# Partition sums of the second modulation in four 32-row strips

**Profile.** The page is one execution under the profiler, slowest core; times in us unless marked ns, Lnnn a source line. Parts: engine busy times, 40 slices in busy tenths (PEclk is TensorE's granted clock), DMA queues, the critical chain, the costliest instruction groups (busy, mean ns, idle before and its releaser), DMA issues. The chain is left out here.

```text
span 1423.7 us, 14250 instructions; the slowest of 8 cores (1397.8 to 1423.7 us)
## 1 busy us (share of the span) xinstructions
PE 883.0 (62%) x4506; PEld 606.8 (43%) x4506; DVE 772.6 (54%) x1013; ACT 299.6 (21%) x482; POOL 457.6 (32%) x414
## 2 busy tenths in 40 slices
PE   0588989898988878999887999987310000000005
PEld 0134767665766657887465788623100000000001
DVE  4233656746857752652216200023498897777786
ACT  4211534443433331222213221211000000000001
POOL 0000335416434440321100000000457687787630
PEclk9677888888999989999979999998755555555555
DMA  8999788758678643642678367499999999999994
GB/s 268 325 341 299 225 273 271 272 163 309 224 228 251 227 145 101 236 128 87 212 230 293 134 223 264 154 329 347 331 344 342 335 341 336 343 337 338 341 335 152
DMA packets 82297, 371.44 MB, mean 261 GB/s; under 512 B 10264, under 2 KB 17240, under 8 KB 56688
## 3 DMA queue, kind: packets, MB, share of 16 engines
q1 hardware_dynamic: 60304, 228.41, 49.2%
q0 software_dynamic: 18432, 134.23, 27.5%
q10 hardware_dynamic: 3488, 7.90, 1.4%
HBM read 360.51 MB, written 9.99 MB: 260 GB/s over the span
## 5 line engine op out<-in xcount | busy, mean ns | idle before, releaser
L1561 POOL DMA_INDIRECT ring<-in_u,expert x64 | 115.9, 1811 | 361.4 <-PE p_rows L1632 295.0
L1681 PE MATMUL p_rows<-x_own,twice_identity 64*64 64x512 f32 x8 | 7.8, 1080 | 355.7 <-DVE h L1813 355.7
L145 PE MATMUL p_unit<-h_hi,unit_high 128*128 128x512 f32 x384 | 173.5, 452 | 5.1 <-PEq L479 4.5
L1778 DVE SCALAR_TENSOR_TENSOR mod_scale<-ring,h 128x2048 f32<-128x2048 f32 x64 | 146.7, 2292 | 33.8 <-DMA ring<-in_u,expert 29.1
L1561 POOL DMA_INDIRECT ring<-in_v,expert x64 | 145.9, 2279 | 49.5 <-issue 18.8
L146 PE MATMUL p_unit<-h_lo,unit_high 128*128 128x512 f32 x384 | 159.8, 416 | 0.0
L147 PE MATMUL p_unit<-h_hi,unit_low 128*128 128x512 f32 x384 | 159.6, 416 | 0.0
L1681 PEld LDWEIGHTS p_rows<-x_own,twice_identity 64*64 64x64 f32 x8 | 1.1, 203 | 361.2 <-issue 361.2
L202 DVE SCALAR_TENSOR_TENSOR mod_acc<-ada,c_act,mod_acc 128x1024 f32<-128x1024 f32 x90 | 131.6, 1462 | 24.1 <-DMA ada<-in_w_ada 18.3
L121 DVE TENSOR_TENSOR unit_low<-unit_raw,unit_high 128x1024 fp32r<-128x1024 f32 x48 | 65.3, 1361 | 87.1 <-ACT unit_high L113 86.7
L145 PEld LDWEIGHTS p_unit<-h_hi,unit_high 128*128 128x128 f32 x384 | 79.3, 206 | 63.3 <-issue 49.2
(11 more groups left out here) (315 smaller groups left out, 1743.0 us busy)
## 6 DMA issues: line engine op xcount, KB each, us to landing
ada<-in_w_ada SPq DMA_DIRECT2D x96, 512.0 KB, 6.5
ada_stage<-in_w_ada SPq DMA_DIRECT2D x32, 1024.0 KB, 16.4
unit_raw<-in_w_head SPq DMA_DIRECT2D x48, 512.0 KB, 8.3
light<-in_w_light SPq DMA_DIRECT2D x32, 512.0 KB, 8.0
value_weights<-in_w_iv SPq DMA_DIRECT2D x32, 512.0 KB, 5.9
ring<-in_w_out SPq DMA_DIRECT2D x16, 1024.0 KB, 10.9
ring<-in_w_query SPq DMA_DIRECT2D x16, 1024.0 KB, 30.5
kept_ht<-turned_tokens ACTq DMA_DIRECT2D x16, 384.0 KB, 5.0
```

What stands on the lines that cost most here:

```text
L145: mm(dst, hi[:, w], tok(k.h_hi, kt), start=kt == 0, stop=False)
L1561: nc.gpsimd.indirect_dma_start(ring[row_place(n)][:], None, dram[table], bass.IndirectOffsetOnAxis(expert[:, pick:pick + 1], 0)).then_inc( ...
L1778: v.scalar_tensor_tensor(products[:], ring[row_place(pick)][:], 1.0, h2[:], ALU.mult, ALU.mult, accum_out=pre[:, pick:pick + 1]).then_inc( ...
```

**Starting point.**

| | before |
|---|---|
| median of 3 runs | 1429.49 us (1425.18 to 1432.04) |
| profiled execution, span of the slowest core | 1423.7 us |
| spans of the eight cores | 1397.8 to 1423.7 us |
| TensorE (PE) busy | 883.0 us, 62% |
| VectorE (DVE) busy | 772.6 us, 54% |
| ScalarE (ACT) busy | 299.6 us, 21% |
| GpSimd (POOL) busy | 457.6 us, 32% |
| DMA | 371.44 MB, mean 261 GB/s |

**Computes.**

```python
sh1, sc1, g1, sh2, sc2, g2 = jnp.split(c_act @ w_ada[l] + b_ada[l], 6, axis=-1)
...
x = x + g1 * (jnp.concatenate([hg_lat, da_lat], axis=-1) @ w_out[l])
x = x + g2 * peer(rmsnorm(x, norm2_g[l]) * (1.0 + sc2) + sh2, ...)
```

**Modification.** The two one-row products of a group become four products of 256 columns. Each has 32 columns of ones as its weights, and writes 32 equal rows in its own quarter of the bank's partitions. All four are issued in the step of the former first half. One ScalarE copy of 128 x 256 takes the bank, and one store takes rows 0, 32, 64 and 96 of it as 1024 consecutive values.

```diff
+STRIP = WIDE // 4
     def summed_at(self, b):
         j, s = divmod(b, len(self.pattern))
-        half = s - (len(self.pattern) - 2)
-        return [(j, half)] if j < self.groups and half >= 0 else []
+        return [j] if j < self.groups and s == len(self.pattern) - 2 else []
...
             if j:
-                dve.wait_ge(z["mod_sum"], 2 * j)
+                dve.wait_ge(z["mod_sum"], j)
...
-    def store(self, nc, act, dram, z, bank, read, mrow, j, half):
-        done = 2 * j + half
-        act.wait_ge(z["mod_sum"], done + 1)
-        if done:
-            act.wait_ge(z["mod_stored"], 16 * done)
-        nc.scalar.activation(mrow[:], bank[0:1, :], ACT.Copy).then_inc(read, 1)
+    def sum(self, nc, k, z, bank, acc):
+        for q in range(4):
+            last = nc.tensor.matmul(bank[32 * q:32 * q + 32, 0:STRIP], k.ones[:, 0:32], acc[:, q * STRIP:(q + 1) * STRIP], start=True, stop=True)
+        last.then_inc(z["mod_sum"], 1)
+
+    def store(self, nc, act, dram, z, bank, read, seen, mrow, j):
+        act.wait_ge(z["mod_sum"], j + 1)
+        if j:
+            act.wait_ge(z["mod_stored"], 16 * j)
+        nc.scalar.activation(mrow[:], bank[:, 0:STRIP], ACT.Copy).then_inc(read, 1)
+        act.wait_ge(read, seen)
+        lo = (self.first + j) * WIDE
+        act.dma_start(dram["mod2"][0, lo:lo + WIDE].rearrange("(q n) -> q n", q=4), mrow[0:P:32, :]).then_inc(z["mod_stored"], 16)
...
-        acc, mrow = sb("mod2_acc", [P, WIDE]), sb("mod2_row", [1, 512])
+        acc, mrow = sb("mod2_acc", [P, WIDE]), sb("mod2_row", [P, STRIP])
...
-            def mod2_sum(j, half):
+            def mod2_sum(j):
                 pe.wait_ge(z["acc"], 17 * j + 17)
-                pe.wait_ge(z["t_read"], turned_before("sum", j, half))
-                mm(T[0:1, :], k.ones[:, 0:1], acc[:, half * 512:(half + 1) * 512], start=True, stop=True).then_inc(z["mod_sum"], 1)
+                pe.wait_ge(z["t_read"], turned_before("sum", j))
+                wide.sum(nc, k, z, T, acc)
```

More of the change, by code:

```diff
@@ L473 @@
 FOLD_AT = {b + 1: l // 8 for b in range(GATE_STEPS) for l in lights_at(b) if l % 8 == 7}
-TURNED = [event for b in range(GATE_STEPS) for event in [("fold", FOLD_AT.get(b))] * (b in FOLD_AT) + [("sum",) + s for s in WIDE_GATES.summed_at(b)]]
+TURNED = [event for b in range(GATE_STEPS) for event in [("fold", FOLD_AT.get(b))] * (b in FOLD_AT) + [("sum", j) for j in WIDE_GATES.summed_at(b)]]
 def gates_and_weights(nc, k, dram):
@@ L539, in _ @@
             sp.wait_ge(z["turned_out"], 16 * KT)
-            sp.wait_ge(z["mod_stored"], 16 * 2 * wide.groups)
+            sp.wait_ge(z["mod_stored"], 16 * wide.groups)
         @block.gpsimd
@@ L675, in folded @@
                     a(raw_part[:], part, ACT.Copy).then_inc(z["t_read"], 1)
[L677 to L681, removed]
             for b in range(GATE_STEPS):
@@ L705, in _ @@
                     folded(FOLD_AT[b])
-                for j, half in wide.summed_at(b):
-                    mod2_row(j, half)
+                for j in wide.summed_at(b):
+                    wide.store(nc, act, dram, z, T, z["t_read"], turned_before("sum", j) + 1, mrow, j)
                 if o == 3:
@@ L874, in _ @@
                     fold(FOLD_AT[b])
-                for j, half in wide.summed_at(b):
-                    mod2_sum(j, half)
+                for j in wide.summed_at(b):
+                    mod2_sum(j)
                 if o == 5:
@@ L944, in keys_and_weights @@
         pt, own = sb("attention_weights", [P, SHARE]), sb("h_own_b", [P, KT, OWN])
-        st, acc, bias, mrow = [sb(f"ada2_{s}b", [P, WIDE]) for s in range(3)], sb("mod2_acc_b", [P, WIDE]), sb("mod2_bias_b", [1, WIDE]), sb("mod2_row_b", [1, 512])
+        st, acc, bias, mrow = [sb(f"ada2_{s}b", [P, WIDE]) for s in range(3)], sb("mod2_acc_b", [P, WIDE]), sb("mod2_bias_b", [1, WIDE]), sb("mod2_row_b", [P, STRIP])
         qa, dan, S, R, T, M = k.da_query, k.da_gain, k.S, k.R, k.T, k.M
@@ L1056, in gate_rows @@
                 a(k.gate_rows[:, g], M[:], ACT.Copy).then_inc(z["m_read"], 1)
[L1058 to L1062, removed]
             act.sem_inc(z["key_out"], 1)
@@ L1084, in _ @@
                     keep_weights(ROTATED_AT[b - 2])
-                for j, half in wide.summed_at(b):
-                    mod2_row(j, half)
+                for j in wide.summed_at(b):
+                    wide.store(nc, act, dram, z, M, z["m_read"], j + 1, mrow, j)
                 for l in GATE_LIGHTS_AT.get(b, ()):
@@ L1185, in turned, with mod2_sum @@
                 last.then_inc(z["pt"], 1)
-            def mod2_sum(j, half):
+            def mod2_sum(j):
                 pe.wait_ge(z["acc"], 17 * j + 17)
-                pe.wait_ge(z["m_read"], 2 * j + half)
-                mm(M[0:1, :], k.ones[:, 0:1], acc[:, half * 512:(half + 1) * 512], start=True, stop=True).then_inc(z["mod_sum"], 1)
+                pe.wait_ge(z["m_read"], j)
+                wide.sum(nc, k, z, M, acc)
             def gate_light(l):
@@ L1196, in gate_light @@
                 if l % 8 == 0:
-                    pe.wait_ge(z["m_read"], 2 * wide.groups + l // 8)
+                    pe.wait_ge(z["m_read"], wide.groups + l // 8)
                 for t in range(2):
@@ L1247, in weighted_sums @@
         st = [nc.alloc_sbuf_tensor_at(f"ada2_{s}c", [P, WIDE], F32, offset=late + (s + 1) * 4 * WIDE) for s in range(4)]
-        wacc, mrow = sb("mod2_acc_c", [P, WIDE]), sb("mod2_row_c", [1, 512])
+        wacc, mrow = sb("mod2_acc_c", [P, WIDE]), sb("mod2_row_c", [P, STRIP])
         Z = [k.psum_a[:, s * 512:(s + 1) * 512] for s in range(2)]
@@ L1304, in take_rows @@
                 a(rows[:], acc, ACT.Copy).then_inc(z["rows"], 1)
[L1306 to L1310, removed]
             for i in range(SLOTS):
@@ L1337, in _ @@
                     a(rs[:], rs[:], ACT.Exp, scale=-0.5).then_inc(z["rs"], 1)
-                for j, half in wide.summed_at(i):
-                    mod2_row(j, half)
+                for j in wide.summed_at(i):
+                    wide.store(nc, act, dram, z, W, z["w_read"], j + 1, mrow, j)
             take_rows(1)
@@ L1408, in fold_gates, with mod2_sum @@
                 last.then_inc(z["part"], 1)
-            def mod2_sum(j, half):
+            def mod2_sum(j):
                 pe.wait_ge(z["acc"], 17 * j + 17)
-                if 2 * j + half:
-                    pe.wait_ge(z["w_read"], 2 * j + half)
-                mm(W[0:1, :], k.ones[:, 0:1], wacc[:, half * 512:(half + 1) * 512], start=True, stop=True).then_inc(z["mod_sum"], 1)
+                if j:
+                    pe.wait_ge(z["w_read"], j)
+                wide.sum(nc, k, z, W, wacc)
             for i in range(SLOTS):
                 weighted(i)
-                for j, half in wide.summed_at(i):
-                    mod2_sum(j, half)
+                for j in wide.summed_at(i):
+                    mod2_sum(j)
                 if i == 1:
```

**Effect.** Change in run time: -0.94%.

The changed kernel took 1415.65 us (median of 5 runs) against 1428.2 us before (5 runs): ratio 0.9906, 95% interval 0.988 to 0.9933, so 10 to 17 us shorter. Measured once more beside the experiments it stood at 0.9928 (0.9899 to 0.9957). I had forecast 1424 us, 5.5 us of gain; about twice that came, and the median lies close to the lower end of the forecast range (1415 us).

The account below looks back on a forecast made before the run. TensorE was taken to set the pace, though not alone. Of 7 to 12 us saved in the sums, about 3.5 us arrives fully and a third of the rest, about 5.5 us in all: 1424 us, between 1415 and 1433 us.

Parts of the forecast that it names:

- 5.5 us of gain: Whole kernel: about 3.5 us arriving late in full, plus a third of the remaining TensorE saving, giving 1424 us.
- TensorE sets the pace, though not alone: Gate stage, 200 to 560 us: TensorE busy 316.60 of 360 us, idle rest owed in good part to VectorE.
- Four 32-column strips cost about 0.6 us a group: Partition sums: four strips at once take about 0.6 us, two at a time 1.2 us.
- 7 to 12 us had been forecast: TensorE's saving in the partition sums: 0.9 to 1.5 us a group, 7 to 12 us over eight groups.
- The price of the old sums, 2.1 us a group: Two one-row products of a group: 1.14 and 0.95 us from start to next start, so 2.1 us.
- Part of what is gained ahead of the sixth group's wait for VectorE is given back in that wait: Gate stage before the sixth group's sum: TensorE's gain partly lost waiting for VectorE; a third counted as arriving.
- About 3.5 us behind the last wait should arrive: One product after the sixth group's wait and one group in each of two later stages: about 3.5 us arrives.
- The merging takes a copy, a store and a wait from ScalarE, mostly beside the path: ScalarE loses a 0.587 us copy and a store a group, and waits of 4.5 and 3.3 us once each.
- The way to the other side: Strips run serially, 2.4 us or more a group, TensorE waits for ScalarE's bank read: 1433 us; slower by over 0.5%: 0.10.
- The tail keeps its length: End of the kernel, bounded by expert transfers: starts earlier and keeps its length.

**Why the prediction found only half of the gain.**

The measured gain of 10 to 17 us has two causes. The larger is that a group's sum was merged into one step. With that alone, and TensorE spending as long in the sums as before (20.1 us against 19.1), the kernel was 0.43% faster than before (0.25 to 0.61%), 6 us. The other is the shorter sums. With them alone, still in two steps, it was 0.28% faster (0.09 to 0.47%), 4 us. Added up they give 0.71%; the changed kernel was faster by 0.94% and by 0.72% in its two sets. The 5.5 us that I forecast were for the shorter sums, and that part was about right in size. The 6 us of the merging are what the forecast lacked.

Point by point:

- TensorE sets the pace, though not alone: right. Four 32-column strips cost about 0.6 us a group: right, 0.57 us where the clock was at its upper level, and 1.01 us at the lower one. The sums took 19.1 us before (mean over the cores) and 6.3 us after, 12.8 us less; 7 to 12 us had been forecast. The price of the old sums, 2.1 us a group, was read from one group at the upper clock level. A sum behind a wait runs at the lower one, 1.87 us for a product of 1.02, and the mean was 2.4 us a group.
- Part of what is gained ahead of the sixth group's wait for VectorE is given back in that wait: right for the shorter sums, and more fully than I said; I counted a third of it as arriving. With products that can't overlap put back into the first five groups alone, 8.9 us more in the sums, the kernel stood at 0.9918 of before, beside 0.9928 of the changed kernel. With strips alone the gate stage kept its length (467.3 against 468.1 us), and TensorE idled 6.4 us more. The merging is not given back there, as VectorE itself came sooner: by the means over the cores it ended its sixth group 434.4 us after the first projection product before, 435.4 us with strips in two steps, and 425.2 to 429.3 us in the four executions with one step.
- About 3.5 us behind the last wait should arrive: right as far as it can be told. From the key stage to the output projection 358.2 us became 354.6 and 356.1 us in the two profiled executions of the changed kernel, though strips in two steps, with sums as short, showed 357.4 us.
- The merging takes a copy, a store and a wait from ScalarE, mostly beside the path: this is the step that failed. The merging was priced at nothing, and it was worth 6 us. At about 290 us the second half of the second group's sum fell in the same step as the turning of own rows into the same bank (the fold), and two engines lost time there. TensorE stood 2.8 us on all eight cores until ScalarE had read the fold, then needed 1.74 us to the next product where 0.95 is usual, and was still at half the clock at 295 us on the core looked at. ScalarE then stood 2.2 us for that sum, copied and stored it, and so came late to its next split of weights, for which VectorE waits. From ScalarE's copy just ahead of the fold to that split it took 7.2 us before and 3.9 us in every kernel with one step, and with that VectorE began its third group 3.3 us sooner. The wait of TensorE stood in the view of the line that I read, one row under the 20.4 us for VectorE:

```profile
  ACT part_raw L675: 2.8, 1
```

  The two projection units around this place took 53.2 us before and 46.4 and 46.2 us after; 48.1 us with one step and full-width products; 50.9 us with strips in two steps.
- The way to the other side, strips one behind another and TensorE standing for ScalarE's read of the bank at the earlier sum, came true in neither part. The earlier sum lies ahead of the fold, so that the bank was free. Full-width products one behind another did cost what I had feared for it, 2.5 us a group (20.1 us over eight), but with the merging that kernel was still faster than before.
- The tail keeps its length: within about 2 us. From the first product with `w_out` to the end it was 503.9 us before and 506.1 and 505.3 us after.

What stays open is how the 6 us of the merging divide between TensorE's 2.8 us and ScalarE's late split, which are one chain in every kernel measured. With only the order of sum and fold turned round in the kernel before, the ratio was 0.9973 (0.9944 to 1.0001). In place of the 2.8 us the fold then waited 1.1 to 1.3 us for ScalarE's copy of the sum, and ScalarE's split came after 5.9 us, not 3.9. No run took away TensorE's wait and nothing else, nor one copy and one store a group and nothing else. That the gain arises at this place is read from the traces, one execution of each kernel: with one step and full-width products the two units were 5.1 us shorter and the whole gate stage 5.7, but other stretches of the same stage differed by up to 3.3 us either way. VectorE begins a group only when the sums of the last are done, but that is not what held it: in the kernel before, VectorE stood for the sums at the start of no group, on no core. A further wait of TensorE for VectorE, at unit 13, is 1.3 to 1.9 us in every kernel with two steps and 0.3 to 0.4 us in every one with one; its cause wasn't tried.

**What to carry to other kernels.**

When small operations share a buffer with something else, write down in which step each use falls and look for two in one step: a wait that stands once in the profile may cost its own length and then some at a lower clock, and it can make a second engine late for its next piece of work. What an engine saves ahead of a wait that another engine ends is worth little until behind that wait, unless the change also lets the other engine come sooner; split a forecast there, and check each part by putting the cost back in that part alone. List every row under "sat idle before it" of a line that a change moves, also the small ones.

**What the runs showed of the hardware.**

In the changed kernel, four products of 128x32 weights on the four column quarters start within 0.02 us of one another and finish as close together at the upper clock level: two instructions each, 256 columns, 0.57 us to the next other product, where one one-row product of 512 columns took 0.95 us. The Trainium skill says of such tiles, in TensorEngine Tiling (Array Packing), Key Properties: "Different tiles can execute LdWeights and Matmul in parallel". The trace agrees. Four full-width products of 256 columns took 1.6 us, one behind another, at the same level. Halving the columns of the strips doesn't halve their time: four strips of 128 columns took 0.36 us.

The same one-row product took 1.02 us or 1.87 us, depending on whether TensorE had been busy or had idled before it (9.19 us idle before a row of 1.86 us, 2.76 us before one of 1.87 us); four strips lasted 0.64 or 1.08 us. So an idle stretch cost more than its length.

The instruction with which ScalarE issues the store took 0.242 us for one row of 2 KB and 0.502 us for four rows of 1 KB from four partitions. One such issue a group costs ScalarE as much as the two before. Four rows of 0.5 KB took 0.501 us, so it went with the number of rows and not with the bytes.
